# First attention of a two-block kernel: keys projected ahead of values, four score banks, row scaling on GpSimd

### What does this kernel compute?

```python
gate_b, gate_c, xs, q_lat, kv_lat, k_rope = jnp.split(h @ w_in, cuts, axis=-1)
y_a = gate_b * depthwise_conv(gate_c * xs, sc_kernel)                  # 3 taps, 512 wide
q = (rms_norm(q_lat, q_norm) @ w_uq).reshape(b, s, 8, 64 + 32)
kv = (rms_norm(kv_lat, kv_norm) @ w_ukv).reshape(b, s, 8, 64 + 64)     # latent 256 -> 1024
q_nope, q_pe, k_nope, v = q[..., :64], q[..., 64:], kv[..., :64], kv[..., 64:]
q_full = concat([q_nope, apply_rope(q_pe)]); k_full = concat([k_nope, apply_rope(k_rope)])
p = softmax(einsum('bqhd,bkhd->bhqk', q_full, k_full) * 96 ** -0.5)    # no mask
y_b = einsum('bhqk,bkhd->bqhd', p, v)
return concat([y_a, y_b]) @ w_out                                      # then MLP, second mixer, MLP, second block
```

### What was edited?

- The key and value product writes all key columns first (both token tiles), then the value columns of tile 0. The value columns of tile 1 go in two halves between the first turns and scores.
- Scores take four PSUM banks in turn in place of two, and the row statistics of four heads are kept.
- The rows are multiplied by their reciprocals on GpSimd; VectorE makes only the reciprocal.
- ScalarE copies the turned probabilities of even heads, VectorE those of odd heads. The key copy of tile 1 goes from VectorE to ScalarE.
- The query rotation comes before the last convolution tap, and both query copies come before the split of piece 13 on ScalarE.
- The lists of all four engines are put in a new order. The split of piece 14 on ScalarE comes after the last exponential, and VectorE copies the last odd turned head between the low parts of pieces 12 and 13.

The diff, with blank lines and part of the indentation left out:

```diff
@@ -343,6 +343,12 @@
 ps = ctx.enter_context(nc.psum_tensor("ps", [P, 8, 512], F32))
 ACC, UP = 0, 4
+KEY_BANK = (UP, UP + 2, UP + 1, UP)
+def per_head(pair, h):
+    return pair[h % 2][:, 2 * (h // 2 % 2):2 * (h // 2 % 2) + 2]
@@ -757,6 +763,11 @@
             factor = row.rearrange("p m t -> p (m t)").unsqueeze(1).to_broadcast([P, 4, T])
             gp.tensor_tensor(gate, gate, factor, ALU.mult).then_inc(S("gate_scaled"), 1)
         gains_product(0, 1)
+        for h in range(NH):
+            gp.wait_ge(S("row_inverse"), h + 1)
+            for m in range(M):
+                gp.tensor_scalar(prob[h % 3][:, m, :], prob[h % 3][:, m, :], per_head(rinv, h)[:, m:m + 1], None,
+                                 ALU.mult).then_inc(S("probs"), 1)
         def mlp(n0, s):
             hi_until(n0 + 3)
@@ -1187,7 +1198,8 @@
                 dve.wait_ge(S("q_rope"), m + 1)
-        for t in range(3):
+        def tap(t):
             for c in range(4):
                 w = vcol("sc", 4 * t + c)
                 if t == 0:
@@ -1195,25 +1207,32 @@
                 else:
                     ins = stt(gate_c[:, c, :], cx[:, c, t:t + T], w, gate_c[:, c, :], ALU.mult, ALU.add)
             link(ins)
+        tap(0)
+        tap(1)
         rope_queries()
+        tap(2)
         def head_max(h):
-            b = h % 2
             dve.wait_ge(S("scores"), h + 1)
-            if h >= 2:
-                dve.wait_ge(S("probs_exp"), h - 1)
-            dve.tensor_reduce(nmx[b][:, 0:2], ps[:, b, :].rearrange("p (m t) -> p m t", m=2), AX, ALU.max,
+            if h >= 4:
+                dve.wait_ge(S("probs_exp"), h - 3)
+            dve.tensor_reduce(per_head(nmx, h), ps[:, h % 4, :].rearrange("p (m t) -> p m t", m=2), AX, ALU.max,
                               negate=True).then_inc(S("row_max"), 1)
-        def head_weigh(h):
-            b = h % 2
+        def head_inverse(h):
             dve.wait_ge(S("probs_exp"), h + 1)
-            link(dve.reciprocal(rinv[b][:, 0:2], rsum[b][:, 0:2]))
-            for m in range(M):
-                tsc(prob[h % 3][:, m, :], prob[h % 3][:, m, :], rinv[b][:, m:m + 1], None, ALU.mult)\
-                    .then_inc(S("probs"), 1)
+            dve.reciprocal(per_head(rinv, h), per_head(rsum, h)).then_inc(S("row_inverse"), 1)
+        def odd_turned(h):
+            dve.wait_ge(S("probs_turned"), h + 1)
+            if h >= 4:
+                dve.wait_ge(S("pv"), h // 2 - 1)
+            dve.tensor_copy(probT[h % 4], ps[:, UP + 2 + h % 2, :].rearrange("p (k t) -> p k t", k=2))\
+                .then_inc(S("probT_odd"), 1)
         def pair_low(p):
@@ -1224,32 +1243,41 @@
             dve.wait_ge(S("k_turned"), j + 1)
             dve.tensor_copy(kT1[0:QKD, 2 * j:2 * j + 2, :],
-                            ps[0:QKD, UP + j, :].rearrange("p (h t) -> p h t", h=2)).then_inc(S("kT"), 1)
-        kv_1 = tall_out(UP, 1).rearrange("p (h d) -> p h d", h=NH)
+                            ps[0:QKD, KEY_BANK[j], :].rearrange("p (h t) -> p h t", h=2)).then_inc(S("kT"), 1)
+        keys_copied(0)
+        tt(gate_b, gate_b, gate_c, ALU.mult).then_inc(S("ya"), 1)
+        head_max(0)
+        head_max(1)
+        keys_copied(1)
+        head_inverse(0)
+        keys_copied(2)
         piece_done(FIRST["w_ukv"])
-        dve.tensor_copy(kf[:, 1, :, 0:NOPE], kv_1[:, :, 0:NOPE]).then_inc(S("kv_1"), 1)
-        tt(gate_b, gate_b, gate_c, ALU.mult).then_inc(S("ya"), 1)
-        keys_copied(0)
-        dve.tensor_copy(v1[:, 1, :, :], kv_1[:, :, NOPE:NOPE + VD]).then_inc(S("kv_1"), 1)
-        keys_copied(1)
-        head_max(0)
-        keys_copied(2)
-        head_max(1)
-        head_weigh(0)
+        dve.tensor_copy(v1[:, 1, :, :], ps[:, UP + 3, :].rearrange("p (h d) -> p h d", h=NH))\
+            .then_inc(S("kv_1"), 1)
+        head_max(2)
+        head_inverse(1)
+        head_max(3)
         keys_copied(3)
-        head_max(2)
-        head_weigh(1)
-        head_max(3)
-        head_weigh(2)
+        head_inverse(2)
+        head_max(4)
+        odd_turned(1)
+        head_inverse(3)
+        head_max(5)
+        head_inverse(4)
+        head_max(6)
+        odd_turned(3)
+        head_inverse(5)
+        head_max(7)
+        head_inverse(6)
         his[0] += 1
         act_lo(gate_b[:, 0:2, :], 0, 2, his[0])
-        for h in range(4, NH):
-            head_max(h)
-            head_weigh(h - 1)
+        odd_turned(5)
+        head_inverse(7)
         pair_low(0)
-        head_weigh(NH - 1)
         w0 = FIRST["w_out"]
+        lo_until(w0)
+        odd_turned(7)
         lo_until(w0 + 1)
         pair_low(1)
         lo_until(w0 + 2)
@@ -1816,11 +1844,11 @@
         for m in range(M):
             src = tall_out(ACC, m, NH * QKD).rearrange("p (h d) -> p h d", h=NH)[:, :, 0:NOPE]
             f(qf[:, m, :, 0:NOPE], src, ACT.Copy).then_inc(S("q_nope"), 1)
-            hi(c + 8 + m)
-        piece_done(FIRST["w_ukv"])
-        kv_0 = tall_out(UP, 0).rearrange("p (h d) -> p h d", h=NH)
-        f(v1[:, 0, :, :], kv_0[:, :, NOPE:NOPE + VD], ACT.Copy)
-        f(kf[:, 0, :, 0:NOPE], kv_0[:, :, 0:NOPE], ACT.Copy).then_inc(S("kv_0"), 1)
+        hi(c + 8)
+        act.wait_ge(S("kv_out"), 1)
+        for m in range(M):
+            ins = f(kf[:, m, :, 0:NOPE], ps[:, UP + 2 * m, :].rearrange("p (h d) -> p h d", h=NH), ACT.Copy)
+        ins.then_inc(S("kv_0"), 1)
         def queries_copied(j):
@@ -1828,8 +1856,11 @@
             f(qT[0:QKD, 2 * j:2 * j + 2, :], ps[0:QKD, ACC + j, :].rearrange("p (h t) -> p h t", h=2),
               ACT.Copy, scale=float(QKD) ** -0.5).then_inc(S("qT"), 1)
-        for j in range(3):
-            queries_copied(j)
+        queries_copied(0)
+        act.wait_ge(S("kv_out"), 2)
+        f(v1[:, 0, :, :], ps[:, UP + 1, :].rearrange("p (h d) -> p h d", h=NH), ACT.Copy).then_inc(S("kv_0"), 1)
+        queries_copied(1)
+        queries_copied(2)
         def pair_out(h, sem, bank, k0):
             act.wait_ge(S(sem), h + 1)
@@ -1845,40 +1876,36 @@
         def head_exp(h):
-            b = h % 2
             act.wait_ge(S("row_max"), h + 1)
             if h >= 3:
                 act.wait_ge(S("probs_turned"), h - 2)
             for m in range(M):
-                ins = f(prob[h % 3][:, m, :], ps[:, b, m * T:(m + 1) * T], ACT.Exp, bias=nmx[b][:, m:m + 1],
-                        accum_out=rsum[b][:, m:m + 1])
+                ins = f(prob[h % 3][:, m, :], ps[:, h % 4, m * T:(m + 1) * T], ACT.Exp,
+                        bias=per_head(nmx, h)[:, m:m + 1], accum_out=per_head(rsum, h)[:, m:m + 1])
             ins.then_inc(S("probs_exp"), 1)
         def head_pair(p):
             pair_out(p, "pv", 4 + p % 2, 4 + p)
-        act.wait_ge(S("ya"), 1)
-        act_high(gate_b, 0, 4)
         head_exp(0)
         head_exp(1)
         queries_copied(3)
+        act.wait_ge(S("ya"), 1)
         head_exp(2)
         prob_turned(0)
         head_exp(3)
-        prob_turned(1)
         head_exp(4)
+        prob_turned(2)
         head_exp(5)
-        prob_turned(2)
-        prob_turned(3)
+        act_high(gate_b, 0, 4)
         head_exp(6)
         head_pair(0)
+        prob_turned(4)
         head_exp(7)
-        prob_turned(4)
-        prob_turned(5)
-        hi(c + 10)
+        hi(c + 9)
         prob_turned(6)
         head_pair(1)
-        prob_turned(7)
+        hi(c + 10)
         head_pair(2)
         head_pair(3)
         boundary_later(1, FIRST["mlp0"] - 1)
@@ -2426,7 +2453,22 @@
                 pe.wait_ge(S("lat_lo"), 3)
             tall(FIRST["w_uq"] + j, ACC, hl2, k, j == 0, j == 1, kn, NH * QKD)
         pe.wait_ge(S("wide_read"), 6)
-        tall(FIRST["w_ukv"], UP, hl2, 3, True, True, 2, 1024)
+        arrived(FIRST["w_ukv"])
+        def keys_or_values(j, m, kks):
+            n = FIRST["w_ukv"]
+            for kk in kks:
+                high, low = hl2[:, 3 + kk, m * P:(m + 1) * P], hl2[:, 3 + kk, T + m * P:T + (m + 1) * P]
+                for i, (lt, tile) in enumerate(((high, w_hi), (high, w_lo), (low, w_hi))):
+                    w = pv(tile, n)[:, kk, :].rearrange("p (h j d) -> p h j d", h=NH, j=2)[:, :, j, :]
+                    ins = mm(ps[:, UP + 2 * m + j, :], lt, w, kk == 0 and i == 0, kk == 1 and i == 2)
+            return ins
+        for m in range(M):
+            ins = keys_or_values(0, m, (0, 1))
+        ins.then_inc(S("kv_out"), 1)
+        keys_or_values(1, 0, (0, 1)).then_inc(S("kv_out"), 1)
         pe.wait_ge(S("q_nope"), 2)
         pe.wait_ge(S("q_rope"), 2)
@@ -2439,30 +2481,33 @@
         def turn_keys_1(j):
-            pe.wait_ge(S("kv_0"), 1)
-            pe.wait_ge(S("kv_1"), 1 + j // 2)
+            pe.wait_ge(S("kv_0"), 2 if j == 2 else 1)
+            if j == 3:
+                pe.wait_ge(S("kT"), 1)
             for h in (2 * j, 2 * j + 1):
                 for m in range(M):
-                    ins = turn(ps[0:QKD, UP + j, (h % 2) * T + m * P:(h % 2) * T + (m + 1) * P], kf[:, m, h, :])
```

(50 more changed lines are left out.)

### Where does the old version spend its time?

The page is one execution under the profiler, slowest core; times in us unless marked ns, Lnnn a source line. Parts: engine busy times, 40 slices in busy tenths (PEclk is TensorE's granted clock), DMA queues, the critical chain, the costliest instruction groups (busy, mean ns, idle before and its releaser), DMA issues.

```text
span 898.2 us, 12926 instructions
## 1 busy us (share of the span) xinstructions
PE 883.8 (98%) x4851; PEld 743.1 (83%) x4851; DVE 691.8 (77%) x731; ACT 289.5 (32%) x567; POOL 297.8 (33%) x205
## 2 busy tenths in 40 slices
PE   9999999999999999999999999999999999999997
PEld 7987798888887787788888888888767988888885
DVE  6699888777777775889777778778578887776775
ACT  6648271111112501354111111554676541111112
POOL 2230223444434432213444443331152223333331
PEclk9999999999999999999999999999999999999999
DMA  8960627555558265216655555366043376555541
GB/s 283 337 231 1 234 98 234 190 191 196 193 223 289 82 202 188 93 68 232 219 192 194 192 204 169 124 236 219 16 189 96 102 239 221 187 186 188 187 163 47
DMA packets 82263, 160.23 MB, mean 178 GB/s; under 512 B 5080, under 2 KB 40426, under 8 KB 82224
## 3 DMA queue, kind: packets, MB, share of 16 engines
q1 hardware_dynamic: 82208, 159.69, 51.8%
q10 hardware_dynamic: 16, 0.00, 0.0%
HBM read 158.63 MB, written 1.05 MB: 178 GB/s over the span
## 4 chain that ended last, share of the span: by engine, by line
PE 88%; DMA 4%; ACT 3%; DVE 2%; POOL 1%; issue 1%; SPq 0%; DVEq 0%; POOLq 0%; ACTq 0%
PE ps L2165 84%; PE ps L2169 3%; DMA raw<-in_even_w_in 2%; DMA raw<-in_odd_w_pw 2%; ACT arena L1665 1%; ACT arena L2057 1%; POOL w_hi L636 0%; DVE arena L1499 0%; ACT arena L1853 0%; DVE w_lo L864 0%; POOL st L675 0%; POOL st L751 0%; DVE x_res L957 0%; DVE st L1495 0%; POOL st L674 0%
## 5 line engine op out<-in xcount | busy, mean ns | idle before, releaser
L864 DVE TENSOR_TENSOR w_lo<-raw,w_hi 128x2048 fp32r<-128x2048 f32 (+2 forms) x134 | 308.9, 2328 | 38.9 <-POOL w_hi L845 21.8
L2165 PE MATMUL ps<-act_hl,w_hi 128*128 128x512 f32 (+1 forms) x1088 | 241.2, 367 | 0.6 <-POOL w_hi L658 0.2
L2165 PEld LDWEIGHTS ps<-act_hl,w_hi 128*128 128x128 f32 x1088 | 182.4, 189 | 30.0 <-issue 1.0
L2165 PE MATMUL ps<-w_hi,act_hl 128*128 128x512 f32 (+3 forms) x656 | 180.9, 382 | 1.2 <-DVE w_lo L864 0.8
L2165 PE MATMUL ps<-w_hi,hl 128*128 128x512 f32 (+1 forms) x648 | 178.3, 388 | 0.0
L651 POOL TENSOR_SCALAR w_hi<-raw 128x2048 fp32r<-128x2048 f32 x48 | 119.0, 2480 | 149.6 <-PE ps L2165 138.7
L2165 PEld LDWEIGHTS ps<-w_hi,act_hl 128*128 128x128 f32 x656 | 118.6, 188 | 25.2 <-issue 3.5
L2165 PEld LDWEIGHTS ps<-w_hi,hl 128*128 128x128 f32 x648 | 119.2, 188 | 23.3
L2165 PEld LDWEIGHTS ps<-act_hl,w_lo 128*128 128x128 f32 x960 | 129.2, 191 | 8.2
L2165 PE MATMUL ps<-act_hl,w_lo 128*128 128x256 f32 x960 | 132.3, 282 | 0.0
L636 POOL TENSOR_SCALAR w_hi<-raw 128x2048 fp32r<-128x2048 f32 (+2 forms) x22 | 50.0, 2276 | 163.9 <-PE ps L2165 111.2
(11 more groups left out here) (241 smaller groups left out, 825.4 us busy)
## 6 DMA issues: line engine op xcount, KB each, us to landing
raw<-in_mlp_w SPq DMA_DIRECT2D x64, 1024.0 KB, 5.2
raw<-in_w_gate SPq DMA_DIRECT2D x22, 512.0 KB, 3.9
raw<-in_w_up SPq DMA_DIRECT2D x22, 512.0 KB, 4.9
raw<-in_w_down SPq DMA_DIRECT2D x11, 1024.0 KB, 5.0
raw<-in_odd_w_pw SPq DMA_DIRECT2D x16, 512.0 KB, 6.2
raw<-in_w_in SPq DMA_DIRECT2D x8, 1024.0 KB, 6.1
raw<-in_even_w_in SPq DMA_DIRECT2D x4, 1024.0 KB, 12.3
raw<-in_even_w_out SPq DMA_DIRECT2D x4, 1024.0 KB, 5.7
```

What stands on the lines that cost most here:

```text
L864: tt(w_lo[slot_of(n)][:, 0:w], raw[slot_of(n)][:, 0:w], w_hi[slot_of(n)][:, 0:w].bitcast(F32), ALU.subtract).then_inc(S("w_split"), pieces ...
L2165: return pe.matmul(o, l, r, start=start, stop=stop, skip_group_check=True)
```

### What were the times without the change?

| | before |
|---|---|
| time, median of 3 | 900.82 us |
| time of the profiled execution | 899.98 us |
| its span | 898.2 us |
| TensorE busy | 883.8 us (98%) |
| VectorE busy | 691.8 us (77%) |
| ScalarE busy | 289.5 us (32%) |
| GpSimd busy | 297.8 us (33%) |
| granted TensorE clock, mean | 0.997 |
| chain that ended last: TensorE | 88% |

### Did it help?

Change in run time: +0.39%.

The changed kernel takes 905.03 us (median of 15 runs, 902.51 to 907.17) against 900.73 us for the kernel before (15 runs beside it). The ratio is 1.0039, with a 95% interval of 1.0029 to 1.0050: slower by about 3.5 us (0.0039 x 900.7; the two medians alone lie 4.30 us apart). The time lies outside the predicted range.

What follows compares the result with a forecast made beforehand. TensorE was taken to bound the kernel nearly everywhere, with some 2.5 us of waits to win in the attention. A likeliest gain of 0.8 us, kept to the end, from 900.73 us before gave 900.0 us, range 898.5 to 901.5.

Steps and rivals of the forecast that it cites:

- the price of a multiplication: Attention: GpSimd multiplies 256 columns in about 0.35 to 0.45 us, a little longer than VectorE, plus a hop.
- The counter-case: Attention: GpSimd's two multiplications exceed 1 us per head, last head and VectorE's low parts slip, 902.0 us; no own chance.
- The expected gain: End of attention: TensorE's piece 13 moves forward only as far as the last reciprocal, likeliest 0.8 us.
- The start: Start of attention: rotation ends about 1 us sooner, six value matmuls fill in, first turn at about 70.7 us.
- The room: Attention, first turn to piece 12: 19.5 us, about 17 of it work, so at most some 2.5 us of waits.
- this smaller term: Attention: the likeliest gain of 0.8 us, from the last reciprocal and piece 13 coming sooner.

### Why was the prediction wrong?

The forecast was 900.0 us, with a range of 898.5 to 901.5, and gave 7% to a loss of more than 0.2%. The kernel became slower by a ratio of 1.0039, about 3.5 us.

**The main cause: multiplying the rows on GpSimd.** With the multiplications alone put back on VectorE, the ratio falls from 1.0039 to 1.0013 (0.9998 to 1.0028), and with the odd turned copies put back on ScalarE as well to 0.9998 (0.9984 to 1.0012). Done alone in the old kernel, that one move gives a ratio of 1.0103; some 1.8 of its 9 us are a stretch of TensorE at 1.2 GHz, which followed a wait of 3.92 us for GpSimd. With the multiplications on GpSimd but by a constant, the ratio is 1.0004. In the profile of the changed kernel GpSimd holds the chain that ended last for 11.35 us of the attention, where before it held none of it, and the stage ends 3.46 us later.

**The step that failed: the price of a multiplication.** I put GpSimd's multiplication of 256 columns at 0.35 to 0.45 us, from a weight split of 1024 columns in 1.05 us. It took 0.93 us. The split multiplies by one constant and adds another; the softmax rows take a different factor in each partition, read from memory. With two constants, as in the split, 256 columns took 0.40 us, within the price worked out from it, so the scaling by columns was sound and the row was of the wrong form. A head then needs 1.85 us on GpSimd, where VectorE needed 0.62 for the two, and in the profile of the changed kernel seven times TensorE's turns waited for it, 3.8 us in all. The Trainium skill, "GPSIMD Engine Reference", section 4.1, calls GpSimd "roughly line-rate" for operations with one input; the trace agrees for a constant factor (0.40 us against VectorE's 0.35 with a row factor) and not for a factor per row (0.93 us).

**The step that was left out: GpSimd waits for VectorE's low parts.** One multiplication of the last head lasted 2.82 us while VectorE made the low part of piece 12 (2.28 us, both inputs in SBUF), which the new list starts 0.24 us after the last reciprocal. In the old kernel with the rows on GpSimd, where two low parts follow each other, it lasted 4.87 us, and with the low part of piece 12 moved behind the last odd turned copy the longest was 1.25. The Trainium skill, "SBUF — State Buffer", section "Who interferes with whom", says that a VectorE instruction with two SBUF inputs contends with a GpSimd instruction that reads SBUF, and calls their shared ports an exclusive lock; the three lengths agree. The trace of the kernel before already had a sign of it: GpSimd's split of 128x2048 took 4.12 us in the stage behind the attention, 97.48 to 101.60, across VectorE's low part at 97.53, while the groups of that split have means of 2.0 to 2.5. What this wait is worth in time is not settled: with the low part moved the ratio was 1.0025 (1.0010 to 1.0040) against 1.0039 (1.0029 to 1.0050). In that profile the last multiplication ended 1.9 us sooner, but about 1.4 us went to a stretch of TensorE at 1.2 GHz (granted clock 0.50 from 92 to 95 us) and 0.4 to a later wait for VectorE.

**The counter-case was the right one, and too small.** "GpSimd's two multiplications take over 1 us for a head" was my way to a loss, at 902.0 us. They took 1.85 us, and the wait for the low part came on top. Its path was another one, though: it had the last head delay VectorE's low parts. In the profile TensorE's turns waited for GpSimd directly, and VectorE was ready 0.34 us before TensorE came to piece 13 (101.02 and 101.36 us).

**The expected gain.** The start was right: the first turn came 3.98 us after ScalarE's first copy of the query product in place of 5.27 (70.44 - 66.46, 72.05 - 66.78), with six matmuls left as filler. But six such matmuls take 1.37 us (67.05 to 68.42 us in the trace before), so most of that is work put off and not won. The room was smaller than forecast, too: I took some 2.5 us of the stage for waits, and the trace before records 1.0 us of waits of TensorE there (0.3 + 0.2 + 0.5). Even with multiplications by a constant (0.40 us) and the low part of piece 12 moved behind the last of them, the ratio was 0.9997 (0.9983 to 1.0011), where I had 0.8 us of gain, a ratio of 0.9991. That lies in the interval, so this smaller term is neither shown nor refuted. I expected the last reciprocal 0.8 us sooner; in that profile it came 22.26 us after the query copy, against 22.15 before. Piece 12 started 0.44 us sooner than before, and a wait for VectorE's low parts gave it back. One of these, of piece 15, lasted 3.99 us in place of 2.28 while GpSimd split a weight piece.

**A second load, not shown in time.** With the rows on VectorE, the odd turned copies on VectorE as well made the way from the query copy to the stretch where TensorE waits for nothing 2.1 us longer (56.17 us, and 54.09 with the copies on ScalarE again). But about 1.6 us of that are a stretch of TensorE at 1.2 GHz, after a wait of 1.89 us for VectorE, in one execution of 906.38 us, where the median was 902.70. And the ratios of 1.0013 (0.9998 to 1.0028) and 0.9998 (0.9984 to 1.0012) overlap, so whether the odd copies cost anything beside the multiplications stays open.

### What carries over to other kernels?

Price a moved instruction from a row of the same form on the new engine, operand kinds included; a row of the same operation with a constant in place of a per-row factor was off by more than two here. Before moving a short link of a chain to GpSimd, look at what VectorE does at the moment when the last link runs, because a long VectorE instruction with two SBUF inputs holds it up. An idle engine (GpSimd had no work in this stage) is no gain if each link of the chain gets three times as long. Before reading a difference of 1 to 2 us between two profiles as a wait, compare the granted clock of the stretch: three of the profiles here hold one at 1.2 GHz that took about as much.

### What did the runs show of the hardware?

- GpSimd's multiplication of 128x256 float32 took 0.92 to 0.93 us with a factor per row and 0.40 us with two constants. VectorE took 0.35 us with a factor per row. That the factor's operand alone makes the difference was not separated from the number of operations.
- In three profiles TensorE's granted clock was 0.50 (1.2 GHz) for 3 to 6 us at the end of the attention, after waits of 1.89 us and 3.92 us and after 2 us with 0.90 us of work. In the changed kernel it stayed at 1.00 from 92 to 95 us with 1.16 us of work, so the same stage did not lose the clock in every profile.
- A GpSimd multiplication that met VectorE's low part (2.28 us) lasted 2.82 us with a row factor and 2.44 with a constant; across two low parts it lasted 4.87 us.
- It goes the other way too: VectorE's low part of piece 15 took 3.65 us in place of 2.28 in the changed kernel. It began at 101.28 us, while GpSimd was splitting a weight piece from 100.61 to 102.80:

```profile
100.61 2.19 POOL L642 TENSOR_SCALAR w_hi<-raw 128x2048 fp32r<-128x2048 f32 x1 [6.14 <-PE ps L2192]
```

```profile
101.28 3.65 DVE L875 TENSOR_TENSOR w_lo<-raw,w_hi 128x2048 fp32r<-128x2048 f32 x1
```
